# Six expert blocks split during the query products, and one one-hot comparison a group

## The chip, the cores and the metric

The kernel runs on one core of a Trainium2 chip. Its time is the device time of an execution in microseconds (us). Its engines are TensorE (PE), VectorE (DVE), ScalarE (ACT), GpSimd (POOL) and SyncE (SP), which here only issues loads. They run their own instruction streams and meet at semaphores.

## The reference

Two transformer blocks over 256 tokens of width 1024. The change is in the last part of the second, a PEER layer with 16384 experts:

```python
q = (xc @ w_query).reshape(PEER_TOKEN_CHUNK, PEER_HEADS, 2, PEER_HALF)
s1 = jnp.einsum('thd,hnd->thn', q[:, :, 0], sub_keys_1).astype(jnp.float32)
s2 = jnp.einsum('thd,hnd->thn', q[:, :, 1], sub_keys_2).astype(jnp.float32)
v1, i1 = lax.top_k(s1, PEER_TOPK)
v2, i2 = lax.top_k(s2, PEER_TOPK)
...
best, pos = lax.top_k(cand, PEER_TOPK)
idx = jnp.take_along_axis(cand_idx, pos, axis=-1)
g = jax.nn.softmax(best, axis=-1)
u = expert_u[idx]
act = jax.nn.gelu(jnp.einsum('td,thkd->thk', xc, u).astype(jnp.float32), approximate=False)
w = (g * act).astype(h.dtype)
return jnp.einsum('thk,thkd->td', w, expert_v[idx])
```

Each token picks 16 of 256 candidates in each of 8 heads, 128 experts in all.

## The kernel before, in words

All inputs and the result are f32. The last 224 tokens aren't gathered: the kernel multiplies them with every expert, in 64 blocks of 256 experts, applies the Gelu, multiplies by a gate that is zero where a token didn't pick the expert, and multiplies by `expert_v`, in 64 blocks again. The first 32 tokens go by gathers on POOL.

**Whole and split.** A product is either whole (`expert_in_whole`, f32 matmuls, L1281) or split. For a split one ACT writes the f16 high half of the scaled weights (`expert_hi`, L2898), DVE the f16 rest (`expert_lo`, L2263), and PE does three f16 matmuls for one (`three`, L674, L677, L680): high x high, high x low, low x high. `WHOLE = 3`: the first three blocks are whole, straight from the ring of load slots and the f32 activations in `HT`.

**Buffers.** Expert rows are loaded by SP into three slots of the ring in turn, 1 MB each; a slot is free again once the low half has been taken (or, for a whole block, once PE has used it). The halves have three buffers (`X`, `spare`, `HT`), so the high half of a block waits until PE is done with the block three earlier, and the low half follows it.

**The stages in order.** (1) The query products, eight of them, split (`split_hi`, `split_lo`; their outputs are evicted by ACT and DVE in turn). (2) A barrier, `phase(1)`: every engine but SP drains and waits for the others. (3) The sub-key products on PE (L1270, f32). (4) The expert blocks 0 to 63 on PE. Beside them DVE searches: `chosen` is one chain of 37 steps. For the first half of the tokens there are 8 steps of sub-key top-16 and 4 of candidates, then 6 of `name_slots`: one that makes numbers ready and lets ACT do the exponential of the gates, four of comparisons and sums in f16 (L2221 to L2229), and one that waits for ACT's exponential and normalises the gates (L2237 to L2241). Then come 8 steps of the second half, the eviction of the first half's slots, and the other 10. (5) From block `LATE = 26` on, one-hots: for a group of 8 tokens DVE builds one-hot matrices of the two slot numbers (L2275, L2276) and two products of them with the gates (L2278, L2280), PE multiplies them (L1317) between the matmuls of that block, and DVE and ACT weigh the answers (L2289, L2303, L2922). 28 groups are spread over the blocks 26 to 61 (`GATES_IN`). (6) The output products.

**What sets the order around the change.** The order is written out by hand. DVE's loop takes, for each block q from 3 on: the one-hots of a group that PE needs in block q+1; the low half of block q+2; so many steps of the search as `SEARCH[q]` says; the weighing of the group before. Eight steps come before the first low half, and two between the first two. ACT's loop takes for each block: its Gelu, at block `EXP_AFTER[t]` the exponential, the high half of block q+3, and its part of the gates. PE transposes the slots after the blocks `SLOTS_AFTER`. An engine runs its stream in order, so what is behind a waiting instruction waits too.

## Time and profile before

| | |
|---|---|
| three runs | 1282.33 us median, 1281.87 to 1283.48 |
| profiled execution | 1281.33 us, span 1280.0 us |
| PE busy | 1222.2 us, 95% |
| DVE busy | 1037.5 us, 81% |
| ACT busy | 641.9 us, 50% |
| POOL busy | 308.0 us, 24% |
| chain that ended last | PE 65%, DVE 21%, DMA 5%, issue 4%, ACT 4% |
| granted PE clock, mean | 0.994 |

"Busy" is the time in which an engine had an instruction running. The span is from the first to the last instruction, the execution's time a little more. The granted clock is the share of full speed that the chip allowed PE. "Idle before, <- X" names what ended the idle time in front of an instruction. The expert blocks start at about 634 us of the span, the output products at about 968 us.

### The profile page before, as it was taken

What the parts mean: (1) busy time and instruction counts of PE and PEld (TensorE: products, weight loads), DVE (VectorE), ACT (ScalarE), POOL (GpSimd) and SP (SyncE); (2) the same over time, 40 slices, a digit from 0 to 9 for tenths busy, and PEclk for the clock granted to TensorE, in tenths of its full rate; (3) what the DMA queues carried; (4) which work ended last, traced back from release to release, by engine and by line L of the source; (5) the groups of instructions that cost most, each with busy time, mean ns of one, the idle gap of its engine ahead of it and who ended that gap; (6) DMA issues with size and microseconds to landing.
All of it is one profiled execution on the core that took longest, in us unless ns stands there. A gap on an engine that the chain in (4) does not pass through costs nothing.

```text
span 1280.0 us, 26647 instructions
## 1 busy us (share of the span) xinstructions
PE 1222.2 (95%) x11350; PEld 1033.1 (81%) x11350; DVE 1037.5 (81%) x1640; ACT 641.9 (50%) x859; POOL 308.0 (24%) x202
## 2 busy tenths in 40 slices
PE   6899888999999999999999999999999999999997
PEld 5545674888844546648998899999999999999996
DVE  5865884899956776777499999999998888989884
ACT  5663231767635435646245455554445554445553
POOL 0322221154500000000102600000003656555640
PEclk9999998999999999999999999999999999999999
DMA  7530003755566322357165675555558999999981
GB/s 308 189 118 12 2 2 132 284 210 197 204 225 250 108 101 97 134 196 251 47 235 199 238 263 204 198 198 198 198 191 302 343 344 359 364 340 388 342 318 34
DMA packets 51350, 266.41 MB, mean 208 GB/s; under 512 B 5136, under 2 KB 5408, under 8 KB 32544
## 3 DMA queue, kind: packets, MB, share of 16 engines
q1 hardware_dynamic: 40192, 226.76, 49.3%
q0 software_dynamic: 10160, 35.96, 7.4%
q10 hardware_dynamic: 880, 1.99, 0.5%
q8 instruction: 90, 1.47, 0.5%
q14 instruction: 28, 0.23, 0.1%
HBM read 262.04 MB, written 2.10 MB: 206 GB/s over the span
## 4 chain that ended last, share of the span: by engine, by line
PE 65%; DVE 21%; DMA 5%; issue 4%; ACT 4%; ACTq 0%; POOL 0%; DVEq 0%; POOLq 0%
PE bank L674 18%; PE bank L677 18%; PE bank L680 18%; DMA arena<-in_expert_rows,arena 5%; PE bank L1103 2%; DVE X L2263 2%; DVE HT L2263 2%; DVE ring L2263 2%; PE bank L1317 2%; DVE arena L2316 1%; PE bank L754 1%; PE bank L1281 1%; DVE ring L1780 1%; PE bank L821 1%; PE bank L1270 1%
## 5 line engine op out<-in xcount | busy, mean ns | idle before, releaser
L674 PE MATMUL bank<-arena 128*128 128x256 f16 (+3 forms) x720 | 216.3, 307 | 0.6 <-DVE arena L1450 0.4
L677 PE MATMUL bank<-arena 128*128 128x256 f16 (+3 forms) x720 | 216.2, 307 | 0.0
L680 PE MATMUL bank<-arena 128*128 128x256 f16 (+3 forms) x720 | 216.1, 307 | 0.0
L1450 DVE SCALAR_TENSOR_TENSOR arena<-ring,arena 128x2048 f16<-128x2048 f32 (+1 forms) x59 | 133.8, 2273 | 31.8 <-ACT arena L2492 31.7
L3186 POOL DMA_INDIRECT arena<-in_expert_rows,arena x32 | 74.2, 2318 | 285.0 <-DVE arena L2316 283.9
L2492 ACT ACTIVATE arena<-ring 128x2048 f16<-128x2048 f32 (+1 forms) x59 | 111.2, 1891 | 28.9 <-PE bank L680 28.9
L2929 ACT CAST arena<-arena 128x448 f16<-128x448 f32 x64 | 36.0, 565 | 136.1 <-PE bank L680 133.7
L3186 POOL DMA_INDIRECT arena<-in_expert_v,arena x32 | 85.9, 2685 | 62.9 <-DVE arena L2334 54.2
L2263 DVE SCALAR_TENSOR_TENSOR HT<-ring,HT 128x2048 f16<-128x2048 f32 x41 | 93.8, 2287 | 8.0 <-ACT HT L2898 7.9
L680 PEld LDWEIGHTS bank<-arena 128*128 128x128 f16 x720 | 70.5, 98 | 36.8 <-issue 0.6
L674 PEld LDWEIGHTS bank<-arena 128*128 128x128 f16 x720 | 70.5, 98 | 36.7 <-issue 2.0
L2263 DVE SCALAR_TENSOR_TENSOR ring<-ring 128x2048 f16<-128x2048 f32 x42 | 96.1, 2287 | 3.2 <-ACT ring L2898 3.2
L677 PEld LDWEIGHTS bank<-arena 128*128 128x128 f16 x720 | 70.5, 98 | 34.8 <-issue 1.2
L2263 DVE SCALAR_TENSOR_TENSOR X<-ring,X 128x2048 f16<-128x2048 f32 x42 | 96.4, 2295 | 2.0 <-ACT X L2898 1.9
L674 PE MATMUL bank<-arena,ring 128*128 128x224 f16 x352 | 91.2, 259 | 2.2 <-DVE small L2307 2.2
L680 PE MATMUL bank<-arena,ring 128*128 128x224 f16 x352 | 91.2, 259 | 0.0
L677 PE MATMUL bank<-small,ring 128*128 128x224 f16 x352 | 91.2, 259 | 0.0
L3001 POOL TENSOR_TENSOR small<-small,cst 128x1 f32<-128x1 f32 (+3 forms) x16 | 18.9, 1179 | 300.1 <-DVE small L1404 300.1
L674 PE MATMUL bank<-arena,X 128*128 128x224 f16 x336 | 87.1, 259 | 1.6 <-DVE small L2307 1.6
L674 PE MATMUL bank<-cst,X 128*128 128x224 f16 x336 | 87.0, 259 | 0.7 <-DVE X L2263 0.7
L674 PE MATMUL bank<-cst,ring 128*128 128x224 f16 x320 | 82.8, 259 | 5.0 <-DVE ring L2263 5.0
L674 PE MATMUL bank<-arena,HT 128*128 128x224 f16 x336 | 87.1, 259 | 0.5 <-DVE small L2307 0.5
(382 smaller groups left out, 3713.2 us busy)
## 6 DMA issues: line engine op xcount, KB each, us to landing
ring<-in_expert_u SPq DMA_DIRECT2D x64, 1024.0 KB
ring<-in_expert_v SPq DMA_DIRECT2D x64, 1024.0 KB
ring<-in_w_in_n SPq DMA_DIRECT2D x24, 1024.0 KB, 4.7
ring<-in_w_up_t SPq DMA_DIRECT2D x22, 1024.0 KB, 5.0
ring<-in_w_down_n SPq DMA_DIRECT2D x11, 1024.0 KB, 4.8
ring<-in_w_out_n SPq DMA_DIRECT2D x8, 1024.0 KB, 4.7
ring<-in_w_query_t SPq DMA_DIRECT2D x8, 1024.0 KB, 4.8
ring<-in_w_in_t SPq DMA_DIRECT2D x3, 1024.0 KB
```

Of the source, the lines that this page charges most:

```text
L674: pe.matmul(out_, stat[0], mov[0], start=start, stop=False, skip_group_check=shared)
L677: pe.matmul(out_, stat[0], mov[1], start=False, stop=False, skip_group_check=shared)
L680: return pe.matmul(out_, stat[1], mov[0], start=False, stop=stop, skip_group_check=shared)
L754: tr = pe.transpose(b[0:rows, i * 128:(i + 1) * 128], src, ident)
L1103: mm = pe.matmul(b[:, :], m.MT[:, 4 * half + c, t * 128:(t + 1) * 128], piece[:, c, :], start=(half == 0 and c == 0), stop=(half == 1 and ...
L1317: mm = pe.matmul(b[:, i * 128:(i + 1) * 128], oh1[:, 2 * hf + i // 2, :, i % 2], oh2[:, part, 2 * hf + i // 2, :, i % 2], start=(part == 0 ...
L1450: nv.scalar_tensor_tensor(out=lo, in0=ld.slot(i), scalar=W_UP, in1=hi, op0=ALU.mult, op1=ALU.subtract).then_inc(s["split_lo"], 1)
L2263: nv.scalar_tensor_tensor(out=m.halves_l[kk], in0=ld.slot(i), scalar=W_UP, in1=m.halves_h[kk], op0=ALU.mult, op1=ALU.subtract).then_inc(s[ ...
L2492: na.activation(hi, ld.slot(i), ACT.Copy, scale=W_UP).then_inc(s["split_hi"], 1)
L2929: na.copy(m.Wh[n % 2][:, :, 0:NT], m.answers[:, 2 * n:2 * n + 2, :]).then_inc(s["w_hi"], 1)
L3001: ng.tensor_tensor(ap, ap, K(m, "half")[:, 0:n], ALU.pow).then_inc(s["rstd"], 1)
L3186: ng.indirect_dma_start(out=m.fetched[n % 3], out_offset=None, in_=k.d["expert_rows" if n < NG else "expert_v"], in_offset=bass.IndirectOf ...
```

## The change

Blocks 0 to 5 are no longer whole: all 64 blocks are split. The halves of the first six are taken during the query products (`EARLY_HI`, `EARLY_LO` give for each query product the blocks whose half ACT or DVE takes behind it). Blocks 0 to 3 have buffers of their own, blocks from 4 on three in turn (`k.halves`). DVE's loop now begins at block 0, without low halves of its own until block 6 (iteration 4). `SEARCH` gives two steps of the search to iterations 0 to 2 and one to each later one. The exponentials are after blocks 8 and 22 (before 6 and 20), the slots are turned after 13 and 26 (before 10 and 24), the groups lie in blocks 28 to 61 (before 26 to 61). The slot numbers are laid out as [pair of tokens][first or second number][token], so one comparison of 2048 elements makes both one-hots of a group where two of 1024 did.

```diff
@@ -33,13 +33,14 @@
 NT = S - NG
 NK = 128 // NG
 GROUPS = NT // 8
-WHOLE = 3
-LATE = 26
-SLOTS_AFTER = (10, 24)
-EXP_AFTER = (6, 20)
-GATES_IN = {LATE + 35 * g // (GROUPS - 1): g for g in range(GROUPS)}
-SEARCH = {3: 1, 4: 1, 5: 2, 6: 1, 7: 1, 8: 2, 9: 1, 10: 2, 11: 1, 12: 1, 13: 1, 14: 1, 15: 2, 16: 2, 17: 1, 18: 1,
-          19: 2, 20: 1, 21: 1, 22: 2}
+EARLY = 6
+LATE = 28
+EARLY_LO = {3: (0,), 4: (1,), 5: (2, 3, 4), 7: (5,)}
+EARLY_HI = {3: (0,), 4: (1, 2), 5: (3,), 6: (4, 5)}
+SLOTS_AFTER = (13, 26)
+EXP_AFTER = (8, 22)
+GATES_IN = {LATE + (61 - LATE) * g // (GROUPS - 1): g for g in range(GROUPS)}
+SEARCH = {**{q: 1 for q in range(64)}, 0: 2, 1: 2, 2: 2}
 
 
 
...
@@ -417,14 +418,16 @@
     m.late = [x_.rearrange("p (j n) -> p j n", j=2) for x_ in late]
     m.Wh, m.Wl = ([f16(x_[:, 256 * k:256 * (k + 1)], 2, 256) for k in range(2)]
                   for x_ in (t[:, 32768:33280], small[:, 512:1024]))
-    m.slots16 = f16(small[:, 512:1024], 4, 256)
+    m.slot_numbers = f16(small[:, 512:768], 128, 2, 2)
+    m.slot_gates = f16(small[:, 768:1024], 2, 256)
     m.iota2 = f16(m.cst[:, 128:256], 128, 2)
     x_ = m.X.rearrange("p t n -> p (t n)")
     ht = m.HT.rearrange("p c n -> p (c n)")
-    m.halves_h, m.halves_l = ([f16(b_[:, 1024 * i:1024 * (i + 1)]) for b_ in (x_, spare, ht)] for i in range(2))
+    first = [t[:, at:at + 2048] for at in (8704, 10752, 29696)] + [lent]
+    m.halves_h, m.halves_l = ([f16(b_[:, 1024 * i:1024 * (i + 1)]) for b_ in first + [ht, x_, spare]] for i in range(2))
     a = Arena(t, 32768, END)
-    m.oh1 = [f16(a.take(512), 4, 128, 2) for _ in range(2)]
-    m.oh2 = [f16(lent[:, 1024 * k:1024 * (k + 1)], 2, 4, 128, 2) for k in range(2)]
+    m.oh_lo = [f16(a.take(512), 4, 128, 2) for _ in range(2)]
+    m.oh = [f16(lent[:, 1024 * k:1024 * (k + 1)], 4, 2, 128, 2) for k in range(2)]
     g = Arena(t, 128 * NT, 32768)
     m.h_rows = g.take(1024)
     m.row_sums = m.h_rows
...
@@ -1271,23 +1274,13 @@
                                start=True, stop=True)
             mm.then_inc(ps.fill("sub", t, q4), 1)
 
-    def expert_in_whole(q):
-
-        w = ld.slot(ld.u[q]).rearrange("p (j c n) -> p j c n", j=2, c=8)
-        b = ps.take(pe, "u", q)
-        pe.wait_ge(*ld.landed(ld.u[q]))
-        for j in range(2):
-            for c in range(8):
-                mm = pe.matmul(b[:, j * 256:j * 256 + NT], w[:, j, c, :], HT[:, c, NG:256], start=(c == 0), stop=(c == 7))
-        mm.then_inc(ps.fill("u", q), 1)
-
     def expert_in(q):
 
-        kk = (q - WHOLE) % 3
+        kk = k.halves(q)
         w_h, w_l = (x_[kk].rearrange("p (j c n) -> p j c n", j=2, c=8) for x_ in (m.halves_h, m.halves_l))
         b = ps.take(pe, "u", q)
         between = gates(GATES_IN[q]) if q in GATES_IN else iter(())
-        pe.wait_ge(s["expert_lo"], q - WHOLE + 1)
+        pe.wait_ge(s["expert_lo"], q + 1)
         for j in range(2):
             for c in range(8):
                 mm = three(b[:, j * 256:j * 256 + NT], (w_h[:, j, c, :], w_l[:, j, c, :]),
...
@@ -1307,25 +1300,22 @@
 
     def gates(g):
 
-        oh1, oh2 = m.oh1[g % 2], m.oh2[g % 2]
+        oh, oh_lo = m.oh[g % 2], m.oh_lo[g % 2]
         for hf in range(2):
             b = ps.take(pe, "G", g, hf, evictions=2)
             if hf == 0:
                 pe.wait_ge(s["one_hots"], g + 1)
             for i in range(4):
                 for part in range(2):
-                    mm = pe.matmul(b[:, i * 128:(i + 1) * 128], oh1[:, 2 * hf + i // 2, :, i % 2],
-                                   oh2[:, part, 2 * hf + i // 2, :, i % 2],
+                    mov = oh_lo[:, 2 * hf + i // 2, :, i % 2] if part else oh[:, 2 * hf + i // 2, 1, :, i % 2]
+                    mm = pe.matmul(b[:, i * 128:(i + 1) * 128], oh[:, 2 * hf + i // 2, 0, :, i % 2], mov,
                                    start=(part == 0), stop=(part == 1))
                     if (i, part) == (3, 1):
                         mm.then_inc(ps.fill("G", g, hf), 1)
                     yield
 
     for q in range(64):
-        if q < WHOLE:
-            expert_in_whole(q)
-        else:
-            expert_in(q)
+        expert_in(q)
         if q in SLOTS_AFTER:
             slots(SLOTS_AFTER.index(q))
 
...
@@ -2139,6 +2129,13 @@
     split_lo(56)
     for c0 in (0, 4):
         lo_T(("merged_T", 1, c0), m.gh, m.gl, c0, 1)
+    def expert_lo(n):
+
+        i, kk = k.expert(n), k.halves(n)
+        nv.wait_ge(s["expert_hi"], n + 1)
+        nv.scalar_tensor_tensor(out=m.halves_l[kk], in0=ld.slot(i), scalar=W_UP, in1=m.halves_h[kk],
+                                op0=ALU.mult, op1=ALU.subtract).then_inc(s["expert_lo"], 1)
+
     added_and_normed("out2", 3, 57)
     for i in range(8):
         if i % 2:
@@ -2146,6 +2143,8 @@
                   ps.tile("query", i)[:, :].rearrange("p (k n) -> p k n", k=2), UN)
         if 61 + i < 65:
             split_lo(61 + i)
+        for n in EARLY_LO.get(i, ()):
+            expert_lo(n)
     phase(1)
 
     def top16(values, val, ix, spare):
...
@@ -2246,38 +2245,35 @@
         b = ps.tile("slots", t)
         sl_ = slice(t * 128, (t + 1) * 128)
         nv.wait_ge(*ps.full("slots", t))
-        nv.tensor_copy(m.slots16[:, 0:2, sl_], b[:, 0:256].rearrange("p (k n) -> p k n", k=2))
-        c = step(nv.tensor_scalar(m.slots16[:, 2, sl_], b[:, 256:384], G_UP, None, ALU.mult))
+        nv.tensor_copy(m.slot_numbers[:, 64 * t:64 * (t + 1)].rearrange("p b k n -> p k b n"),
+                       b[:, 0:256].rearrange("p (k b n) -> p k b n", k=2, n=2))
+        c = step(nv.tensor_scalar(m.slot_gates[:, 0, sl_], b[:, 256:384], G_UP, None, ALU.mult))
         after(c)
-        nv.scalar_tensor_tensor(out=m.slots16[:, 3, sl_], in0=b[:, 256:384], scalar=G_UP, in1=m.slots16[:, 2, sl_],
+        nv.scalar_tensor_tensor(out=m.slot_gates[:, 1, sl_], in0=b[:, 256:384], scalar=G_UP, in1=m.slot_gates[:, 0, sl_],
                                 op0=ALU.mult, op1=ALU.subtract).then_inc(ps.empty("slots", t), 1)
         yield
 
     second, naming = choose(1), [name_slots(0), name_slots(1)]
     chosen = all_of(choose(0), naming[0], itertools.islice(second, 8), slots_evicted(0), second, naming[1])
 
-    def expert_lo(n):
-
-        i, kk = k.expert(n), n % 3
-        nv.wait_ge(s["expert_hi"], n + 1)
-        nv.scalar_tensor_tensor(out=m.halves_l[kk], in0=ld.slot(i), scalar=W_UP, in1=m.halves_h[kk],
-                                op0=ALU.mult, op1=ALU.subtract).then_inc(s["expert_lo"], 1)
-
     def one_hots(g):
-        t0, oh1, oh2 = NG + 8 * g, m.oh1[g % 2], m.oh2[g % 2]
-        shape = [128, 4, 128, 2]
-        numbers = m.iota2.unsqueeze(1).broadcast_to(shape)
-        of = [m.slots16[:, i, t0:t0 + 8].rearrange("p (b n) -> p b n", b=4).unsqueeze(2).broadcast_to(shape)
-              for i in range(4)]
+        t0, oh, oh_lo = NG + 8 * g, m.oh[g % 2], m.oh_lo[g % 2]
+
+        def gates(part, pairs):
+            of = m.slot_gates[:, part, t0:t0 + 2 * pairs].rearrange("p (b n) -> p b n", n=2)
+            return of.unsqueeze(2).broadcast_to([128, pairs, 128, 2])
+
         nv.wait_ge(*ps.free("slots", t0 // 128))
         if g >= 2:
             nv.wait_ge(*ps.full("G", g - 2, 1))
-        c = step(nv.tensor_tensor(oh2[:, 0], numbers, of[1], ALU.is_equal))
-        nv.tensor_tensor(oh1, numbers, of[0], ALU.is_equal)
+        shape = [128, 8, 128, 2]
+        numbers = m.slot_numbers[:, t0 // 2:t0 // 2 + 4].rearrange("p b k n -> p (b k) n")
+        c = step(nv.tensor_tensor(oh.rearrange("p b k a n -> p (b k) a n"), m.iota2.unsqueeze(1).broadcast_to(shape),
+                                  numbers.unsqueeze(2).broadcast_to(shape), ALU.is_equal))
         after(c)
-        c = step(nv.tensor_tensor(oh2[:, 1], oh2[:, 0], of[3], ALU.mult))
+        c = step(nv.tensor_tensor(oh_lo, oh[:, :, 1], gates(1, 4), ALU.mult))
         after(c)
-        nv.tensor_tensor(oh2[:, 0], oh2[:, 0], of[2], ALU.mult).then_inc(s["one_hots"], 1)
+        nv.tensor_tensor(oh[:, 0:4, 1], oh[:, 0:4, 1], gates(0, 4), ALU.mult).then_inc(s["one_hots"], 1)
 
     def weigh(g):
 
...
@@ -2352,19 +2348,16 @@
                             op1=ALU.min).then_inc(s["iota"], 1)
     for _ in range(8):
         next(chosen)
-    expert_lo(0)
     nv.wait_ge(s["iota"], 2)
-    for _ in range(2):
-        next(chosen)
-    expert_lo(1)
-    for q in range(WHOLE, 64):
+    for q in range(64):
         if q == SLOTS_AFTER[1] + 1:
             next(slots_evicted(1))
         if q + 1 in GATES_IN:
             one_hots(GATES_IN[q + 1])
-        expert_lo(q + 2 - WHOLE)
+        if q + 2 >= EARLY:
+            expert_lo(q + 2)
         for _ in range(SEARCH.get(q, 0)):
-            next(chosen)
+            next(chosen, None)
         if q - 1 in GATES_IN:
             weigh(GATES_IN[q - 1])
         if q == 63:
...
@@ -2871,6 +2864,23 @@
         split_hi(j)
     for c0 in (0, 4):
         hi_T(("merged_T", 1, c0), m.gh, c0, 1)
+    def expert_hi(n):
+        i, kk = k.expert(n), k.halves(n)
+        na.wait_ge(*ld.landed(i))
+        if n == 3:
+            na.wait_ge(s["split_lo"], 65)
+        elif n == 4:
+            na.wait_ge(s["h_split"], 12)
+        elif n == 5:
+            na.wait_ge(s["x_kept"], 32)
+        elif n == 6:
+            na.wait_ge(*ps.full("sub", 1, 3))
+        elif 7 <= n < 67:
+            na.wait_ge(*ps.full("u", n - 3))
+        elif n >= 67:
+            na.wait_ge(s["v_done"], n - 66)
+        na.activation(m.halves_h[kk], ld.slot(i), ACT.Copy, scale=W_UP).then_inc(s["expert_hi"], 1)
+
     added_and_normed("out2", 3, 57)
     for i in range(8):
         if i % 2 == 0:
@@ -2878,30 +2888,19 @@
                   ps.tile("query", i)[:, :].rearrange("p (k n) -> p k n", k=2), UN)
         if 61 + i < 65:
             split_hi(61 + i, ps.full("query", i))
+        for n in EARLY_HI.get(i, ()):
+            expert_hi(n)
     phase(1)
     for t in range(2):
         for q4 in range(4):
             use = ("sub", t, q4)
             evict(use, m.sl[t][:, 4 * q4:4 * q4 + 4, :], four(ps.tile(*use)[:, :]))
 
-    def expert_hi(n):
-        i, kk = k.expert(n), n % 3
-        na.wait_ge(*ld.landed(i))
-        if n == 0:
-            na.wait_ge(s["x_kept"], 32)
-        elif n == 2:
-            na.wait_ge(*ps.full("u", WHOLE - 1))
-        elif 3 <= n < 67 - WHOLE:
-            na.wait_ge(*ps.full("u", n - 3 + WHOLE))
-        elif n >= 67 - WHOLE:
-            na.wait_ge(s["v_done"], n - 66 + WHOLE)
-        na.activation(m.halves_h[kk], ld.slot(i), ACT.Copy, scale=W_UP).then_inc(s["expert_hi"], 1)
-
     def gelu(q):
 
         n = k.gated(q)
         src = ps.tile("u", q)[:, :].rearrange("p (j n) -> p j n", j=2)
-        scale = 1.0 if q < WHOLE else UN
+        scale = UN
         na.wait_ge(*ps.full("u", q))
         if n:
             if q - LATE >= 2:
...
@@ -2939,7 +2938,10 @@
             if q == EXP_AFTER[t]:
                 na.wait_ge(s["gate_in"], t + 1)
                 na.activation(m.slot_gate[t], m.slot_gate[t], ACT.Exp).then_inc(s["gate_exp"], 1)
-        expert_hi(q + 3 - WHOLE)
+        if q == 0:
+            expert_hi(EARLY)
+        if q + 3 > EARLY:
+            expert_hi(q + 3)
         if q in GATES_IN:
             keep_gates(GATES_IN[q])
 
...
@@ -3202,8 +3204,7 @@
     read += [ps.full("out", g, 1) for g in range(2)]
     read += [(s["split_lo"], j + 1) for j in range(65)]
     read += [ps.full("sub", 1, 3)]
-    read += [ps.full("u", q) if q < WHOLE else (s["expert_lo"], q - WHOLE + 1) for q in range(64)]
-    read += [(s["expert_lo"], 64 - WHOLE + q + 1) for q in range(64)]
+    read += [(s["expert_lo"], n + 1) for n in range(128)]
     for i, src in enumerate(ld.src):
         if i == ld.at["w_in_n"]:
             sp.dma_start(m.cst[:, 576:NCONST], k.d["consts"][:, 576:NCONST]).then_inc(s["rest_landed"], 16)
...
@@ -3275,7 +3276,11 @@
         return (k.s["proj_half"], (j - 2) // 2 + 1) if j % 2 == 0 else k.ps.full("proj", (j - 2) // 2, 1)
 
     def expert(n):
-        return k.ld.u[n + WHOLE] if n < 64 - WHOLE else k.ld.v[n - 64 + WHOLE]
+        return k.ld.u[n] if n < 64 else k.ld.v[n - 64]
+
+    def halves(n):
+
+        return n if n < 4 else 4 + (n - 4) % 3
 
     def answered(g):
 
@@ -3288,6 +3293,7 @@
     k.kept = nc.dram_tensor("x_kept", (2, 128, D), F32, kind="Internal").ap()
     k.split_load, k.split_buffer = split_load, split_buffer
     k.first_load, k.first_buffer, k.first_read = first_load, first_buffer, first_read
+    k.halves = halves
     k.expert, k.answered, k.gated = expert, answered, gated
     tensor_program(k)
     vector_program(k)
...
```

The rest of the diff is the same renumbering in the output products (`64 - WHOLE + q` becomes `64 + q`, the buffer `k.halves(64 + q)`).

## Rows read from the trace of the kernel before

**Rows 1.** waits of PE, 626 to 760 us: us in total, times, longest

```profile
PE bank L674 <- DVE ring L2263: 5.0, 3, 2.3
```

**Rows 2.** waits of PE, 760 to 1262 us

```profile
PE bank L674 <- DVE small L2307: 4.4, 6, 1.2
```

**Rows 3.** line 1281's matmuls: ns min/median/max, first and last start

```profile
L1281 PE MATMUL bank<-HT,ring x96: 352/352/356, 634.5 to 652.4; 128*128 128x224 f32 x96
```

**Rows 4.** timeline of ACT, 750 to 770 us: start us, us, instruction

```profile
757.68 0.54 ACT L2912 ACTIVATE arena<-bank 128x448 f32<-128x448 f32 x1 [2.26 <-PE bank L680]
762.28 0.54 ACT L2912 ACTIVATE arena<-bank 128x448 f32<-128x448 f32 x1 [2.26 <-PE bank L680]
767.21 0.55 ACT L2912 ACTIVATE arena<-bank 128x448 f32<-128x448 f32 x1 [2.59 <-PE bank L680]
```

**Rows 5.** timelines of ACT, DVE and PE at the end of the query products

```profile
621.17 0.60 ACT L2455 ACTIVATE arena<-bank 128x512 f32<-128x512 f32 x1 [9.88 <-PE bank L680]
...
626.41 0.69 DVE L1413 TENSOR_SCALAR arena<-bank 128x512 f32<-128x512 f32 x1 [9.79 <-PE bank L680]
...
627.25 0.57 PE L1270 MATMUL bank<-ring,arena 128*128 128x128 f32 x3 [0.88 <-DVEq L1399]
```

**Rows 6.** DMA issues: KB each, median us to landing

```profile
ring<-in_w_query_t SPq DMA_DIRECT2D x8, 1024.0 KB, 4.8
```

**Rows 7.** timeline of DVE through the search

```profile
629.09 0.49 DVE L2152 MAX8 arena<-arena 128x8 f32<-128x128 f32 x2 [1.24 <-ACT arena L2453]
...
680.96 1.22 DVE L2221 TENSOR_TENSOR arena<-cst,arena 128x2048 f16<-128x2048 f16 x1
682.22 1.23 DVE L2224 TENSOR_TENSOR arena<-arena 128x2048 f16<-128x2048 f16 x1
683.36 2.28 DVE L2263 SCALAR_TENSOR_TENSOR ring<-ring 128x2048 f16<-128x2048 f32 x1
685.56 0.68 DVE L2227 TENSOR_TENSOR arena<-arena 128x1024 f16<-128x1024 f16 x1
...
687.74 0.27 DVE L2237 TENSOR_REDUCE arena<-arena 128x8 f32<-128x128 f32 x1
...
688.49 2.29 DVE L2263 SCALAR_TENSOR_TENSOR HT<-ring,HT 128x2048 f16<-128x2048 f32 x1
```

**Rows 8.** waits of DVE, 626 to 760 us

```profile
DVE HT L2263 <- ACT HT L2898: 2.4, 1, 2.4
...
DVE X L2263 <- ACT X L2898: 0.5, 1, 0.5
```

**Rows 9.** timeline of ACT at the first exponential

```profile
671.42 0.54 ACT L2912 ACTIVATE arena<-bank 128x448 f32<-128x448 f32 x1 [2.26 <-PE bank L680]
...
673.28 0.31 ACT L2941 ACTIVATE arena<-arena 128x128 f32<-128x128 f32 x1
```

**Rows 10.** timeline of DVE in the gates

```profile
764.59 0.68 DVE L2275 TENSOR_TENSOR ring<-cst,small 128x1024 f16<-128x1024 f16 x1
...
765.79 0.68 DVE L2278 TENSOR_TENSOR ring<-ring,small 128x1024 f16<-128x1024 f16 x1
...
767.11 2.29 DVE L2263 SCALAR_TENSOR_TENSOR X<-ring,X 128x2048 f16<-128x2048 f32 x1
...
912.28 1.06 DVE L2289 SCALAR_TENSOR_TENSOR arena<-bank,arena 128x408 f32<-128x408 f32 x2
```

**Rows 11.** windows: length; busy us of PE, PEld, DVE, ACT, POOL; clock; DMA share; GB/s

```profile
64.00:96.00 32.00, 29.72 (x239) 15.66 (x239) 19.73 (x32) 22.26 (x30) 7.87 (x10) 0.95 0.33 118
192.00:224.00 32.00, 27.19 (x75) 13.55 (x75) 12.92 (x26) 4.85 (x9) 5.00 (x4) 0.89 0.34 132
905.00:925.00 20.00, 20.00 (x229) 20.00 (x228) 19.52 (x25) 10.42 (x18) 0.00 (x0) 1.00 0.53 191
```

**Rows 12.** timeline of PE: first matmul after two stalls

```profile
63.74 1.09 PE L754 MATMUL bank<-cst,arena 128*128 128x128 f32 x4 [2.78 <-DVE arena L1671]
...
197.64 1.09 PE L754 MATMUL bank<-cst,HT 128*128 128x128 f32 x4 [4.81 <-issue]
```

More of the change, by code:

```diff
@@ L1334, in expert_out @@
     def expert_out(q, banks):
-        kk = (64 - WHOLE + q) % 3
+        kk = k.halves(64 + q)
         w_h, w_l = (x_[kk].rearrange("p (j c n) -> p j c n", j=2, c=8) for x_ in (m.halves_h, m.halves_l))
@@ L1347, in expert_out_ready @@
     def expert_out_ready(q):
-        pe.wait_ge(s["expert_lo"], 64 - WHOLE + q + 1)
+        pe.wait_ge(s["expert_lo"], 64 + q + 1)
         pe.wait_ge(s["w_lo"], q + 1)
@@ L2382, in vector_program @@
         if q + 2 < 64:
-            expert_lo(64 - WHOLE + q + 2)
+            expert_lo(64 + q + 2)
             w_lo(q + 2)
@@ L2950, in scalar_program @@
         if q + 3 < 64:
-            expert_hi(64 - WHOLE + q + 3)
+            expert_hi(64 + q + 3)
         if 64 + q == ROW_GELU:
```

## Prediction

> **What bounds the kernel now.** I read the waits first, then the timelines of DVE and ACT around them, then busy time by windows. TensorE (PE) sets the end, with one soft stretch. From the start of the expert blocks to 760 us it waits on the low-half split of DVE; the largest line is three waits of 5.0 us in total [rows 1]. From 760 us to the end of the experts the only wait that counts is 4.4 us on w_lo [rows 2]. So a block of expert products costs its matmuls, unless the low half is late. Three prices follow.
> - A whole (f32) block: 96 matmuls (32 a block), from 634.5 to 652.4 + 0.35 = 652.7 us [rows 3]: 6.05 us a block.
> - A split (f16) block: the Gelus that follow two blocks stand at 757.68 and 762.28 us [rows 4]: 4.60 us. The next one, at 767.21, is 4.93 later: a block and a turn of the slots, 0.33 us.
> - The stalls: from 652.7 us to the end of block 25 at 767.2 us [rows 3, 4] are 114.5 us, for 23 split blocks (105.8) and two turns (0.7). PE stood 8.0 us.
>
> **The change, part by part.** I go to the end of block 25 first. What comes behind is the same 38 blocks and 28 groups.
>
> *Three blocks whole to split:* 3 x (6.05 - 4.60) = 4.4 us less PE work.
>
> *Six splits in the query products.* ACT stood 9.88 us and DVE 9.79 us for PE late in that stage [rows 5], so five of the six pairs (about 1.9 us on ACT, 2.2 on DVE each) lie beside PE work. A ring load lands 4.8 us after its issue [rows 6]; loads 3, 4 and 5 follow the low halves of 0, 1 and 2, from about 612 us on, so load 5 is there by about 624 us and its high half is done by 627. The sixth low half isn't hidden: it stands on DVE behind the eviction of query 7, which runs from 626.41 to 627.1 us, and ahead of DVE's barrier. That barrier releases PE at 627.25 us today [rows 5]. All engines start the next phase one low half, 2.2 us, later (the split at 683.36 us hands over at 685.56 [rows 7]). Bounds: 2.2 us, and 3.5 if load 5 shares its bandwidth with load 6. I take 2.2. PE's queue of queries is not touched; behind the barrier wait the sub-key products, DVE's search and POOL's copies, all moved alike.
>
> *Block 6.* Block 0 starts at 634.5 + 2.2 = 636.7 us, and block 5 ends 27.6 us later, at 664.3. DVE starts its search at 629.09 + 2.2 = 631.3 us [rows 7]. In the loop, the low half of block 6 comes behind 15 steps of the search, in iteration 4. Today the same 15 steps, one more (1.26 + 1.14 = 2.40 us, 680.96 to 683.36), seven low halves and two waits on ACT (2.4 and 0.5 us [rows 8]) fill 629.09 to 683.36 us [rows 7]: 54.27 - 2.4 - 7 x 2.2 - 2.9 = 33.6 us for the 15. So the low half ends at 631.3 + 33.6 + 2.2 = 667.1 us, and PE stands 2.8 us. No cover: the search holds DVE.
>
> *The exponential moves from block 6 to block 8, and what waits for it moves the other way.* The 18th step of the search normalises the gates, and it waits for ACT's exponential. Today it is called in iteration 8 and the exponential follows the Gelu of block 6, so it never waits. With two steps in iterations 0 to 2 and one from then on, it is called in iteration 6, while the exponential follows the Gelu of block 8. The low half of block 9 is behind that step on DVE. Low halves 7 and 8 are issued by then (671.7 and 676.1 us), so PE runs blocks 6 to 8 from 667.1 to 680.9 us. Then in a row: Gelu and exponential, 671.42 to 673.28 + 0.31 us today [rows 9], 2.2 us; the three gate operations 687.74 to 688.49 us [rows 7], 0.8 us; the low half, 2.2 us. Block 9 starts at 686.1 us. PE stands 5.2 us. This wait is in the program, not in a guess of durations; only its size moves, by some tenths.
>
> *Blocks 9 to 25.* A low half (2.2) and the longest step (2.4) are 4.6 us, a block's time: PE doesn't wait again. 17 blocks and a turn are 78.5 us: block 25 ends at 764.6 us; the second turn, 0.3 us, now comes after block 26. So 764.9 against 767.2: 2.3 us earlier. The ledger gives the same: -4.4 - 8.0 + 2.2 + 2.8 + 5.2 = -2.2 us. I take -2.2.
>
> *The second exponential* (block 22, its step in iteration 25), the slots' evictions (iterations 15 and 27) and the numbers' new layout: each wait is over when DVE gets there, since the low half issued just before already needed a later block. 0 us.
>
> *One comparison for two.* Two comparisons of 1024 elements take 764.59 to 765.79, 1.20 us [rows 10]; an operation of 2048 elements of the same broadcast kind hands over to one that depends on it after 1.26 us [rows 7]. So 0.06 us more a group, since the second comparison used to hide the wait between the first and the multiplication. Bounds: 0.1 us less and 0.3 more a group, if the blocks with gaps in the other operand cost something.
>
> The Trainium skill (VectorE: DVE Perf Modes, section on the TRN2 errata) charges each SBUF operation a fixed latency of 58 cycles, or about 150 as it measured, so one instruction fewer in 28 groups would free an estimated 1.7 to 4.4 us of DVE. The rows speak against it here: overlapped instructions don't pay it, a dependent one does. By the page the term of the next paragraph would be about 0 and the sum 1.2 us lower.
>
> *Groups packed closer.* 28 groups go into blocks 28 to 61, not 26 to 61: 0.82 a block against 0.78. A group costs DVE 2.52 us of one-hots and 1.06 of weighing late on [rows 10]; 0.046 groups x 3.6 + 0.8 x 0.06 = 0.21 us a block more. DVE is busy 19.52 of 20 us at 905 to 925 us, with PE at 20.00 [rows 11]: 0.13 us a block free. The deficit of 0.08 us a block first eats DVE's lead and then meets PE in the last ten or so blocks of the gates. Bounds: 0, if the lead of two blocks holds, and 34 x 0.08 = 2.7 us. I take 1.2.
>
> *PE's clock.* This kernel's rows show the granted clock fall to the lower level (1.2 GHz) after PE stood 2.78 us, and after 4.81 us [rows 12]; the stretches around them have 0.95 and 0.89 of 32 us [rows 11], so 1.6 and 3.5 us of full speed were lost. The new stall of 5.2 us is longer than both. PE is dense behind it: I take 1.6 us for it. For the stall of 2.8 us I take nothing, since the stalls of up to 2.3 us in this stage kept a full clock. Bounds for both together: 0 and 5.1 us.
>
> *The output products* from block 64 on keep their order, buffers and gathers: the 4.4 us of [rows 2] move with the rest.
>
> **Sum.** -2.2 + 1.2 + 1.6 = +0.6 us. On the profiled execution (1281.33 us, span 1280.0) that is 1281.9 us. The median of the runs is 1.0 us above that execution, so the forecast is 1282.33 + 0.6 = 1282.9 us. A measurement of this kernel tells about 0.2%, 2.6 us, from no change: below 1279.8 is faster, above 1284.9 slower.
>
> **Rivals.**
> 1. *Slower: the clock.* Both new stalls, at block 6 and at block 9, let the clock fall, for 1.6 and 3.5 us: -2.2 + 1.2 + 5.1 = +4.1, 1286.4 us. For: the falls after 2.78 and 4.81 us. Against: the longer loss was in a stretch of thin PE work. It decides from 3.6 us of lost clock on. Chance 0.20.
> 2. *The covers hold:* no fall of the clock and no late DVE stall: -2.2, 1280.1 us; with 0.5 us from a cheaper comparison 1279.6. For: DVE's lead, and PE's full clock in this stage today. Chance 0.20, half of it past the faster bound.
> 3. *The gate step doesn't stop DVE:* without that stall and its clock, -2.2 - 5.2 + 1.2 = -6.2, 1276.1 us. For: only that I miscount the steps. Against: today's timeline, where the step's operations stand just where this count puts them (687.74 us, behind the low half of iteration 8, block 10). Chance 0.07.
> 4. *The merged comparison loses its rate:* at half the elements a cycle it takes 1.2 us more a group, DVE binds all gate blocks, and about 28 us are added: 1310 us. Against: 2048 elements of this broadcast kind ran in 1.23 us [rows 7]. Chance 0.03.
>
> The forecast itself has 0.50, with a range of its own of 1280.5 to 1284.7 us. Faster: 0.10 (rival 2) + 0.07 + 0.03 of the likeliest's tail = 0.20. Slower: 0.15 of rival 1, 0.03 of rival 4, 0.04 of tail = 0.22. Same: 0.58. The range reaches over rivals 1 and 2 and leaves 3 and 4 out: 1278.6 to 1286.4 us.
>
> **What the changed profile would show.** The first sub-key matmul at 629.4 us; 288 f16 matmuls for blocks 0 to 5 and no f32 expert ones; PE waiting on DVE for 2 to 3 us at about 664 us and for 5 us at about 681 us, the second with DVE waiting on ACT's exponential, and nothing of the sort from there to 760; block 25's Gelu at 764.6 us, or 766.2 with the clock below full behind 686 us; one 2048-element comparison of 1.2 us a group; waits of PE on one-hots of about 1 us in all above 900 us. I am wrong if PE's gap at 681 us is missing or over 7 us, if a second stretch stalls it, or if the barrier moves by more than 3.5 us.

## The result: 0.3% slower, and the profile after

The changed kernel takes 1287.59 us (median of 6 runs, 1283.71 to 1288.75); the kernel before took 1282.66 us beside it (6 runs, 1281.14 to 1284.91). The ratio is 1.0031, 95% interval 1.0018 to 1.0045: 4 to 5 us slower, more than the 0.2% that can be told from no change. The forecast was 1282.9 us, with a range of 1278.6 to 1286.4 us. The changed kernel was measured once more, in a later comparison: 1.0042.

The profiled execution took 1288.63 us, span 1287.3; before, 1281.33 and 1280.0. The page's second part, of the changed kernel, has PE and its clock by fortieths of the span (32.2 us each):

```profile
PE   6899898999999999999998999999999999999997
PEclk9999998999999999999998999999999999999999
```

The stage of the change is slices 20 to 24 (counted from 1). One digit of PEclk is lower there, the 22nd. The waits say why. PE of the changed kernel, 620 to 770 us (us in total, times, longest):

```profile
PE bank L677 <- DVE ring L2136: 8.2, 2, 5.4
PE bank L1273 <- DVEq L1389: 3.0, 1, 3.0
```

Before, beside the three waits of [rows 1], the same stretch has

```profile
PE bank L674 <- DVE HT L2263: 1.2, 1, 1.2
PE bank L674 <- DVE X L2263: 0.7, 1, 0.7
```

So five soft waits on low halves, 6.9 us in all and the longest 2.3 us, have become two, 2.8 and 5.4 us, and the wait at the barrier grew from 0.9 [rows 5] to 3.0 us. DVE of the same kernel around these waits (start, us, instruction, idle before it):

```profile
626.25 2.28 DVE L2136 SCALAR_TENSOR_TENSOR X<-ring,X 128x2048 f16<-128x2048 f32 x1
...
665.43 2.28 DVE L2136 SCALAR_TENSOR_TENSOR ring<-ring 128x2048 f16<-128x2048 f32 x1
...
685.72 0.28 DVE L2236 TENSOR_REDUCE arena<-arena 128x8 f32<-128x128 f32 x1 [9.16 <-ACT arena L2940]
...
686.27 0.29 DVE L2240 TENSOR_TENSOR arena<-arena 128x128 f32<-128x128 f32 x1
686.48 2.28 DVE L2136 SCALAR_TENSOR_TENSOR ring<-ring 128x2048 f16<-128x2048 f32 x1
```

The first row is block 5's low half ahead of the barrier. The second is block 6's: done at 667.7 us. The last three are of the gate step and block 9's low half, with DVE idle for 9.16 us until the exponential. ACT of the same kernel (the 0.5 us rows are the Gelus that close a block):

```profile
642.09 0.54 ACT L2911 ACTIVATE arena<-bank 128x448 f32<-128x448 f32 x1 [2.71 <-PE bank L683]
...
674.32 0.55 ACT L2911 ACTIVATE arena<-bank 128x448 f32<-128x448 f32 x1 [6.89 <-PE bank L683]
...
683.52 0.54 ACT L2911 ACTIVATE arena<-bank 128x448 f32<-128x448 f32 x1 [2.26 <-PE bank L683]
684.08 1.28 ACT L2940 ACT_TABLE_LOAD   x1
685.38 0.31 ACT L2940 ACTIVATE arena<-arena 128x128 f32<-128x128 f32 x1
...
695.71 0.55 ACT L2911 ACTIVATE arena<-bank 128x448 f32<-128x448 f32 x1 [6.92 <-PE bank L683]
...
769.63 0.55 ACT L2911 ACTIVATE arena<-bank 128x448 f32<-128x448 f32 x1 [2.26 <-PE bank L683]
```

These are blocks 0, 6, 8, 9 and 25. Block 5's Gelu stands at 665.09 us, five blocks of 4.60 behind block 0's. Block 6 then took 9.23 us, though PE waited only 2.8; block 9 took 12.19 us, though it waited 5.4. So 9.23 - 4.60 - 2.8 = 1.8 us and 12.19 - 4.60 - 5.4 = 2.2 us are no wait and no extra work. The granted clock fell there. Windows of the changed kernel (length; busy us of PE, PEld, DVE, ACT, POOL; clock; DMA share; GB/s):

```profile
626.00:632.00 6.00, 3.37 (x17) 3.37 (x18) 3.68 (x9) 0.59 (x1) 2.57 (x5) 0.72 0.87 281
632.00:666.00 34.00, 33.05 (x337) 32.79 (x336) 33.55 (x204) 12.62 (x17) 3.99 (x16) 1.00 0.17 44
666.00:676.00 10.00, 8.14 (x68) 7.43 (x69) 9.93 (x7) 3.11 (x3) 0.00 (x0) 0.83 0.55 189
676.00:684.00 8.00, 7.48 (x79) 7.23 (x76) 0.55 (x2) 3.49 (x4) 0.00 (x0) 1.00 0.44 160
684.00:698.00 14.00, 9.09 (x74) 8.25 (x75) 12.21 (x40) 7.03 (x7) 8.60 (x12) 0.76 0.44 152
706.00:762.00 56.00, 56.00 (x587) 55.99 (x585) 52.70 (x158) 30.79 (x28) 20.36 (x17) 1.00 0.70 258
```

A clock of 0.72 over 6 us, 0.83 over 10 and 0.76 over 14 mean 3.4, 3.4 and 6.7 us at the lower level (half speed, 1.2 GHz). Each begins in or just behind one of the three waits. The kernel before had 1.00 in all of this stage. From 706 to 762 us PE waits for nothing.

The ledger at block 25: 769.63 against 767.21 us [rows 4], 2.4 us later, where the forecast had block 25 at 764.6 us, 2.6 earlier, or at 766.2 with its clock term. From there to block 63's Gelu it is 204.0 us (to 973.67) against 200.8 (before's stands at 968.04), 3.2 us more. The output products add 1.7, up to the end of the span: w_lo waits are 5.6 us, before 4.4 [rows 2]. PE, 770 to 1270 us:

```profile
PE bank L677 <- DVE small L2303: 5.6, 8, 1.1
PE bank L1311 <- DVE ring L2276: 2.5, 4, 0.8
```

The second line is PE waiting for one-hots. Before, that wait was

```profile
PE bank L1317 <- DVE ring L2280: 0.2, 1, 0.2
```

### The profile page after: what moved, and what is told of

Read it like the earlier page. It is cut to its first block, busy times and chain, and to the rows that moved or that the text cites. A ratio compares the mean times of both kernels' runs of the same rounds, so it can differ in the third digit from the quotient of the medians.

```text
span 1287.3 us, 26714 instructions
## 1 busy us (share of the span) xinstructions
PE 1222.7 (95%) x11398; PEld 1032.0 (80%) x11398; DVE 1045.1 (81%) x1613; ACT 646.8 (50%) x860; POOL 311.5 (24%) x202
## 4 chain that ended last, share of the span: by engine, by line
PE 63%; DVE 21%; DMA 6%; issue 5%; ACT 4%; DVEq 0%; ACTq 0%; POOL 0%; POOLq 0%
PE bank L677 18%; PE bank L683 18%; PE bank L680 18%; DMA arena<-in_expert_rows,arena 4%; DVE HT L2136 2%; PE bank L1106 2%; DVE ring L2136 2%; DVE ring L2271 2%; DVE X L2136 2%; DMA ring<-in_expert_v 1%; PE bank L757 1%; DVE arena L2285 1%; DVE arena L2312 1%; DVE ring L1770 1%; DVE arena L2274 1%
## 5 line engine op out<-in xcount | busy, mean ns | idle before, releaser
L2136 DVE SCALAR_TENSOR_TENSOR X<-ring,X 128x2048 f16<-128x2048 f32 x41 | 93.7, 2285 | 5.8 <-ACT X L2882 5.8
L677 PE MATMUL bank<-cst,ring 128*128 128x224 f16 x336 | 88.7, 264 | 8.2 <-DVE ring L2136 8.2
L677 PE MATMUL bank<-arena,HT 128*128 128x224 f16 x352 | 91.2, 259 | 2.2 <-DVE small L2303 2.2
L683 PE MATMUL bank<-arena,HT 128*128 128x224 f16 x352 | 91.2, 259 | 0.0
L680 PE MATMUL bank<-small,HT 128*128 128x224 f16 x352 | 91.2, 259 | 0.0
L680 PE MATMUL bank<-cst,ring 128*128 128x224 f16 x336 | 88.7, 264 | 0.0
L683 PE MATMUL bank<-cst,ring 128*128 128x224 f16 x336 | 88.6, 264 | 0.0
```

The source lines that it names most:

```text
L677: pe.matmul(out_, stat[0], mov[0], start=start, stop=False, skip_group_check=shared)
L680: pe.matmul(out_, stat[0], mov[1], start=False, stop=False, skip_group_check=shared)
L683: return pe.matmul(out_, stat[1], mov[0], start=False, stop=stop, skip_group_check=shared)
L2136: nv.scalar_tensor_tensor(out=m.halves_l[kk], in0=ld.slot(i), scalar=W_UP, in1=m.halves_h[kk], op0=ALU.mult, op1=ALU.subtract).then_inc(s[ ...
```

## The experiments

All ratios are to the kernel before, measured on the same chip. The runs stand in three groups, one chip each. Only the group of the second fill, the last low half and the groups up to block 62 has the changed kernel beside it; elsewhere a difference to it is one of two ratios, uncertain by some 0.1 to 0.2%. Single profiles differ from medians by up to 3 us here, so an effect is read in the profile at the block where it arises, and in the median as a whole.

**The exponential where the search needs it.**

```diff
-EXP_AFTER = (8, 22)
+EXP_AFTER = (5, 22)
```

> The changed kernel with the first exponential after block 5 instead of block 8; nothing else. Theory (stalls and clock): the wait of 5.4 us in front of block 9 and the 2.2 us of half-speed matmuls behind it are gone, the Gelu of block 25 moves from 769.6 to about 762 us, and the kernel takes 1287.6 - 7.6 = 1280.0 us. Rival (DVE binds the search anyway): DVE's work up to block 25 hardly fits, so PE waits for later low halves instead, the Gelu of block 25 stays near 769 and the time within 2 us of 1287.6.

Measured: 1280.85 us, 0.9990 (0.9981 to 0.9999); against the changed kernel 0.41% less, some 5.3 us (the theory had 7.6; the rival is out). Waits of its PE, 620 to 770 us, and three windows:

```profile
PE bank L1273 <- DVEq L1389: 3.0, 1, 3.0
PE bank L677 <- DVE ring L2136: 1.8, 1, 1.8
```

```profile
626.00:632.00 6.00, 3.15 (x18) 3.15 (x19) 4.44 (x13) 0.68 (x2) 2.57 (x5) 0.81 0.85 264
...
666.00:676.00 10.00, 8.68 (x91) 8.65 (x92) 9.93 (x9) 7.21 (x7) 0.00 (x0) 1.00 0.58 211
...
684.00:698.00 14.00, 14.00 (x149) 14.00 (x147) 14.00 (x55) 7.03 (x6) 7.42 (x6) 1.00 0.65 226
```

Block 9's wait is gone and its fall of the clock with it: block 9's Gelu stands at 685.91 us, four blocks of 4.60 behind block 5's and 2.0 us more. That is 9.8 us earlier than in the changed kernel, 7.6 of them at block 9 (5.4 wait, 2.2 clock); the other 2.2 is block 6, whose wait is 1.8 us this time and keeps the full clock. The order of two instructions on two engines was the dearest part of the change: 7.6 us in the profile, 5.3 by the ratios.

**The waits kept, the clock held up.** Matmuls whose results are thrown away run in PE's three waits (24, 29 and 56 of them), so that PE is busy there.

```diff
+    idle_work(first_sub, 24)
...
+        idle_work(b, {6: 29, 9: 56}.get(q, 0))
```

> The changed kernel with throw-away matmuls of 224 columns on PE ahead of its three new waits: 24 behind PE's own drain at the barrier, 29 ahead of block 6, 56 ahead of block 9 (2.2, 2.7 and 5.2 us at full speed), each into the bank that is used next. No wait is shortened. Theory (the clock is a cost of its own): the granted clock stays at 1.00 from 600 to 760 us, and what half speed cost behind the three waits (1.6 + 1.8 + 2.2 us by the changed profile) comes back: 1287.6 - 5.6 = 1282.0 us. Rival (the clock is only a symptom, DVE sets when blocks can start): blocks 7 and 10 wait for their low halves instead, the gain is under 1.5 us: 1286 to 1288 us.

Measured: 1285.16 us, 1.0033 (1.0022 to 1.0044). The theory's number was missed. The clock was full from 600 to 760 us and block 25 came at 765.26 us, 4.4 earlier than in the changed kernel's profile, but the ratio is no lower than its 1.0031. A fill that outlasts its wait isn't the reason, though the next expectation says so for block 6. PE, the first matmul of that block:

```profile
667.12 0.27 PE L677 MATMUL bank<-cst,ring 128*128 128x224 f16 x1 [0.42 <-DVE ring L2145]
```

PE still waited 0.4 us behind the fill there. The changed kernel had not been run on this chip, so the two ratios are not a close comparison. The fill was run again, with smaller fills, on a chip with the changed kernel beside it:

```diff
+    idle_work(first_sub, 22)
...
+        idle_work(b, {6: 17, 9: 54}.get(q, 0))
```

> Throw-away matmuls in the three waits again, but fewer, so that they end with the waits: 22 at the barrier, 17 ahead of block 6, 54 ahead of block 9 (2.1, 1.6 and 5.0 us at full speed; the first try's 29 ahead of block 6 outlasted a wait of 1.8 us). Theory (the half clock is a cost of its own): with the clock at 1.00 through 600 to 760 us it takes 3.5 to 5.5 us less than the changed kernel on the same chip. Rival (the extra work on PE brings a fall of the clock or a delay somewhere else, and the half clock is no separate cost): within 1.5 us of the changed kernel, as the first try's median was beside that of two comparisons.

> The changed kernel once more, unchanged, so that the next three stand beside it on one chip. Both theories: a ratio to the kernel before of 1.002 to 1.005, some 4 us slower.

Measured on one chip: the changed kernel 1287.57 us, 1.0042 (1.0026 to 1.0057), with the fill 1284.88 us, 1.0017 (1.0006 to 1.0029): 2.7 us less, below the theory's 3.5 and above the rival's 1.5. The two intervals overlap by 0.03%. The smaller fills changed nothing else: the Gelus of blocks 6, 9 and 25 stand within 0.02 us of the first fill's. Yet the two ratios, 1.0033 and 1.0017, differ by 2 us, which shows how far a ratio of one group can be trusted beside that of another. Two windows of the changed kernel's second profile, then of the one with the fill:

```profile
666.00:674.00 8.00, 5.27 (x55) 5.24 (x56) 7.93 (x7) 2.81 (x3) 0.00 (x0) 1.00 0.41 132
684.00:694.00 10.00, 5.87 (x32) 4.83 (x33) 9.00 (x32) 3.96 (x4) 6.34 (x10) 0.66 0.36 120
```

```profile
626.00:632.00 6.00, 5.35 (x49) 5.10 (x50) 4.60 (x14) 1.29 (x3) 2.57 (x5) 1.00 0.85 262
...
684.00:698.00 14.00, 13.83 (x145) 13.50 (x143) 14.00 (x53) 6.97 (x6) 8.85 (x13) 1.00 0.52 179
```

In the first pair block 6 waited 2.8 us as in the first profile, and the clock did not fall. The fall after 2.8 us is a matter of the execution; the one after 5.4 us stood both times, and cost 3.0 us this time. With the fill the clock is 1.00 from 600 to 760 us and block 25 is 4.4 us earlier than in the second profile too (765.25 against 769.70). The mean clock of the whole execution was 0.988 or 0.989 in all six runs of the changed kernel and 0.991 to 0.994 in the twelve with the fill, so the falls are not peculiar to the profiled execution. The clock is a cause in its own right: 4.4 us in a pair of profiles, 2.7 in the medians.

**Two comparisons again**, on the new layout.

```diff
-        c = step(nv.tensor_tensor(oh.rearrange("p b k a n -> p (b k) a n"), ...
+        for kth in (1, 0):
+            ins = nv.tensor_tensor(oh[:, :, kth], m.iota2.unsqueeze(1).broadcast_to(shape), of, ALU.is_equal)
```

> The changed kernel with two comparisons of 1024 elements a group again, in the new layout. Theory (the merged comparison exposes the wait for its result): a group's one-hots take 2.52 instead of 2.59 us, PE's waits on one-hots above 900 us fall from 2.5 to about 1.7 us, the time by 0.8 us, too little to measure. Rival (a fixed cost for each instruction, which the merging saves): one-hots take 0.06 to 0.16 us more a group, DVE loses 1.7 to 4.4 us in the gate blocks and PE 1 to 3 us of it: 1288.6 to 1290.6 us.

Measured: 1285.24 us, 1.0029 (1.0018 to 1.0039). DVE in a group of the changed kernel, then of this one:

```profile
866.37 1.22 DVE L2271 TENSOR_TENSOR ring<-cst,small 128x2048 f16<-128x2048 f16 x1
867.62 0.69 DVE L2274 TENSOR_TENSOR arena<-ring,small 128x1024 f16<-128x1024 f16 x1
```

```profile
864.05 1.29 DVE L2274 TENSOR_TENSOR ring<-cst,small 128x1024 f16<-128x1024 f16 x2
865.25 0.68 DVE L2278 TENSOR_TENSOR arena<-ring,small 128x1024 f16<-128x1024 f16 x1
```

One comparison holds the next instruction off for 1.25 us, two for 1.20: that instruction started at 865.25 us, before the second of the two comparisons ended (864.05 + 1.29 = 865.34), because it needs only the first. PE's waits on one-hots fall from 2.5 to 1.5 us, and blocks 25 to 63 from 204.0 to 203.0 us. In the profile merging costs about 1 us up to block 63; the medians, of two groups, can't show so little. In the output products this profile has one more fall of the clock, behind a wait of 2.3 us:

```profile
1038.15 0.26 PE L677 MATMUL bank<-arena,ring 128*128 128x224 f16 x1 [2.27 <-DVE small L2307]
1038.00:1044.00 6.00, 5.85 (x44) 5.24 (x45) 6.00 (x8) 0.30 (x1) 3.73 (x3) 0.72 0.82 290
```

The fixed latency that the Trainium skill (VectorE: DVE Perf Modes, the section on the TRN2 errata) charges each SBUF operation would make two comparisons the dearer way; these rows show the reverse.

**The late gates alone**, in the kernel before.

```diff
-LATE = 26
-GATES_IN = {LATE + 35 * g // (GROUPS - 1): g for g in range(GROUPS)}
+LATE = 28
+GATES_IN = {LATE + 33 * g // (GROUPS - 1): g for g in range(GROUPS)}
```

> The kernel before, with its 28 groups in blocks 28 to 61 instead of 26 to 61, all else as it was (three whole blocks, two comparisons). Theory (the closer packing makes DVE late): PE's waits on one-hots rise from 0.2 to about 1.5 us, the kernel before plus 1.3 us. Rival (the late waits of the changed kernel come from its start, from the lead that DVE lacks after the search): 0.2 us of waits as before, plus 0 to 0.3 us.

Measured: 1284.97 us, 1.0013 (1.0003 to 1.0022), 1.7 us; the theory had 1.3 and the rival is out. One-hot waits go from 0.2 to 1.5 us, blocks 25 to 63 take 202.7 us against 200.8. So of the 3.2 us by which this stretch is longer in the changed kernel 1.9 are the packing, 1.0 the merged comparison and 0.3 the turn of the slots that now lies in it. Spreading the groups one block further in the changed kernel was the obvious mending:

```diff
-GATES_IN = {LATE + (61 - LATE) * g // (GROUPS - 1): g for g in range(GROUPS)}
+GATES_IN = {LATE + (62 - LATE) * g // (GROUPS - 1): g for g in range(GROUPS)}
```

> The changed kernel with its 28 groups in blocks 28 to 62 instead of 28 to 61. Theory (the closer packing makes DVE late in the last blocks with gates): PE's waits on one-hots fall from 2.5 to about 1.5 us, 1 us less in all. Rival (they come from the single blocks' own length, the weighing of 488 columns, not from the density): 2.5 us of waits as before, or more, since the last group now stands beside the first two w_lo: up to 1 us more.

Measured: 1290.59 us, 1.0066 (1.0053 to 1.0080), 3.0 us worse: the theory is refuted. One-hot waits fell to 1.3 us, but the last group now meets the first w_lo. PE, 970 to 1000 us, and the window:

```profile
PE bank L677 <- DVE small L2303: 2.7, 1, 2.7
```

```profile
970.00:980.00 10.00, 7.27 (x60) 6.48 (x59) 9.01 (x12) 4.17 (x7) 0.00 (x0) 0.84 0.86 323
```

A wait of 2.7 us, and a clock of 0.84 behind it (the changed kernel has 1.00 there). In this kernel the denser packing up to block 61 is the cheaper of the two.

**The last low half behind the barrier.**

```diff
-EARLY_LO = {3: (0,), 4: (1,), 5: (2, 3, 4), 7: (5,)}
+EARLY_LO = {3: (0,), 4: (1,), 5: (2, 3, 4)}
     phase(1)
+    expert_lo(5)
```

> The changed kernel with the low half of block 5 behind the barrier instead of ahead of it. Theory (it holds the barrier, and half a clock follows the longer wait): PE's wait at the barrier falls from 3.0 to 0.9 us, the clock stays full there, the first block starts 3.5 us earlier; DVE stands 2.2 us there for ACT's first eviction, so its search starts no later. 1287.6 - 3.5 = 1284.1 us, or 3.5 us less than the changed kernel beside it. Rival (DVE's chain to block 9 sets the time, and it is only moved): DVE starts its search later against the barrier by what it loses, and the gain is under 1.5 us.

Measured: 1286.47 us, 1.0032 (1.0019 to 1.0044), 1.1 us less than the changed kernel; the rival is right. Its windows:

```profile
626.00:632.00 6.00, 5.58 (x50) 5.61 (x51) 5.76 (x23) 2.92 (x5) 2.56 (x5) 1.00 1.00 288
...
666.00:676.00 10.00, 10.00 (x84) 9.19 (x83) 8.38 (x7) 2.34 (x2) 0.00 (x0) 0.78 0.64 226
```

The barrier wait is 0.9 us and its fall of the clock is gone, and block 0 ends 3.7 us earlier (638.44). But block 6's low half hangs on DVE's chain of search and low halves, not on PE: it waits 4.4 us now, with the longer fall behind it:

```profile
665.75 0.35 PE L677 MATMUL bank<-cst,ring 128*128 128x224 f16 x1 [4.35 <-DVE ring L2136]
```

Two of the 3.7 us are left at block 25 (767.74). Together with the exponential moved:

> The changed kernel with the exponential after block 5 and the low half of block 5 behind the barrier; the merged comparison and the place of block 6's low half stay. Theory (behind the barrier DVE's chain sets blocks 6 to 25, and PE's earlier start only lengthens its waits): it gains over the changed kernel what the exponential gives, 6 us, and 1 to 2 us from DVE's search starting earlier: the kernel before less 2 to 3 us. Rival (PE's start sets the time): 6 + 3.5 us, the kernel before less 5 us, as with all remedies together.

Measured: 1279.29 us, 0.9973 (0.9959 to 0.9986), between both theories' numbers. Block 6 waited 4.2 us and its passage cost 2.5 us more by the clock; block 25 ended at 761.13 us, later than with the exponential moved alone (759.84), though the ratio is 0.2% lower. The two ratios are of two groups and their intervals overlap, so whether the low half's new place adds anything here isn't shown.

**The exponential's order alone**, in the kernel before:

```diff
-EXP_AFTER = (6, 20)
+EXP_AFTER = (10, 20)
```

> The kernel before, with its first exponential after block 10 instead of block 6; nothing else. The gate step, called in iteration 8, then waits for ACT as it does in the changed kernel. Theory (that order alone costs the stall and, behind it, the half clock): PE stands 5.2 us in front of block 11 and runs some 2.2 us longer behind it at half clock; DVE's later lateness stays. The kernel before plus 7.5 us: 1290.2 us. Rival (the stall takes the place of the waits of 8 us that DVE caused there anyway): plus 2 us at most, 1284.7 us.

Measured: 1288.55 us, 1.0044 (1.0030 to 1.0058): 5.8 us, near the 7.5 expected, and the rival's 2 is out. Waits of its PE in this stage:

```profile
PE bank L674 <- DVE ring L2263: 3.5, 2, 2.3
PE bank L1303 <- DVE arena L2241: 3.2, 1, 3.2
PE bank L674 <- DVE HT L2263: 1.6, 1, 1.6
```

```profile
684.00:698.00 14.00, 9.15 (x93) 8.62 (x91) 8.35 (x11) 9.18 (x8) 2.19 (x5) 0.93 0.38 141
698.00:706.00 8.00, 8.00 (x60) 7.11 (x59) 8.00 (x43) 0.94 (x2) 4.66 (x8) 0.70 0.71 249
```

The stall is in two pieces: 3.2 us in front of the turn of the slots, which waits for the gate step, and 1.6 in front of block 11, whose low half is behind that step. The clock falls with it (0.93 of 14 us and 0.70 of 8 lose 3.4 us of full speed, 6.8 us at half). The two waits on the ring are elsewhere, 1.2 us early in the stage and 2.3 us later on. PE and a window of this kernel, then of the kernel before at the same wait:

```profile
740.27 0.29 PE L674 MATMUL bank<-cst,ring 128*128 128x224 f16 x1 [2.31 <-DVE ring L2263]
738.00:746.00 8.00, 5.73 (x43) 5.12 (x44) 8.00 (x32) 2.34 (x2) 2.93 (x1) 0.79 0.84 290
```

```profile
733.31 0.26 PE L674 MATMUL bank<-cst,ring 128*128 128x224 f16 x1 [2.31 <-DVE ring L2263]
730.00:738.00 8.00, 5.69 (x61) 5.47 (x58) 8.00 (x31) 2.34 (x2) 3.67 (x2) 1.00 0.81 272
```

The same wait of 2.31 us had a full clock behind it before and 3.4 us of half clock here; that block took 1.5 us longer. So the order of the exponential costs as much in a kernel that has nothing else of the change, but part of what this run lost is a second fall of the clock, behind a wait that was there anyway.

**Everything that paid, together:** the exponential after block 5, block 5's low half behind the barrier, block 6's one step of the search earlier, and two comparisons.

```diff
-EXP_AFTER = (8, 22)
+EXP_AFTER = (5, 22)
...
+        if q == 3:
+            expert_lo(6)
+        if q + 2 > EARLY:
...
```

> All remedies together: exponential after block 5, the low half of block 5 behind the barrier (where DVE stands 2.2 us for ACT's first eviction), the low half of block 6 one search step earlier, two comparisons. Theory: 7.6 us from the exponential, 2.2 us of barrier and 1.6 us of its half clock, 1.8 us of the half clock at block 6 (its stall of 2.8 us is divided over blocks 6 and 7, under 2.3 us each), 0.8 us from the comparisons: 1287.6 - 14.0 = 1273.6 us. Rival (DVE binds the search): DVE's sum of work up to block 27 is as before and only waits that were PE's alone come back: 1278 to 1282 us.

Measured: 1276.86 us, 0.9963 (0.9949 to 0.9976): faster than before by 0.24 to 0.51% and than the changed kernel by about 0.7%. The forecast of 1273.6 was too low; the rival's 1278 to 1282 too high. PE, 620 to 770 us:

```profile
PE bank L677 <- DVE ring L2136: 2.3, 1, 2.3
PE bank L677 <- DVE HT L2136: 1.8, 1, 1.8
PE bank L1273 <- DVEq L1389: 0.9, 1, 0.9
```

The wait before block 6 is split over blocks 6 and 7, neither is over 2.3 us, and the clock is full through the stage in this profile; after waits of 2.3 us it fell in two other runs, so that part may be luck. Block 25 ends at 758.58 us, 8.6 before the kernel before; 961.58 against 968.04 us at block 63. The rest is given back by the late gates (203.0 us for that stretch) and w_lo (6.2 us).

## Why the prediction was wrong

Step by step, with the forecast first:

- *Barrier, +2.2:* right. The first sub-key matmul starts at 628.63 us, 1.4 later; DVE's eviction of query 7 ahead of it, where only the execution differs, was 0.8 us early (625.64 us; 626.50 in the second profile).
- *Three blocks whole to split, 4.60 each:* right. Blocks 0 to 5 stand 4.60 apart.
- *Block 6, 2.8:* right, in size and place; other executions of this chain had 1.8 us.
- *Block 9 waits for the exponential, 5.2:* right, 5.4. The whole chain is where the count of steps put it.
- *No further wait to 760 us:* right.
- *The clock, 1.6 for one stall:* **this is the step that failed.** Three falls cost 5.4 us in the profile: 1.4 at the sub-key products (8.66 us from first to expert product, 7.22 before), 1.8 at block 6, 2.2 at block 9. Three separate errors are in it. The wait at the barrier was priced as a delay and never as a stall of PE, though 0.9 + 2.2 = 3.1 us was over the 2.78 us after which [rows 12] showed a fall. Block 6's 2.8 us was given zero because this stage had stood 2.3 us; the sample nearer in length was the other one, and even 2.3 us is no safe length (the kernel before with its exponential after block 10, and the run with two comparisons). And block 9's fall was priced at 1.6 us though its stall was longer than the one that had lost 3.5; it cost 2.2 and 3.0 us in the two profiles. Rival 1 had two of the three falls, at 5.1 us together where they cost 4.0; its chance of 0.20 was too small, and with the third its own number would have been over 1286.4.
- *Late gates, 1.2:* right in kind, mis-sized: 2.9 (1.9 packing, 1.0 comparison). The bound of 2.7 held both parts, since the comparison's 0.06 us a group was in the rate, and the 2.9 lie just above it. The comparison's own price was right (a group's one-hots take 2.59 us merged and 2.53 with two comparisons); what failed is the 1.2 taken between the bounds, for a lead of DVE that was used up sooner.
- *Output products unchanged:* 1.7 us longer in this pair. Over all profiles block 63 to the end is 312.0 to 314.3 us (the longest with the fall behind 2.3 us in it), so this is not settled as an effect of the change.

By terms: forecast +0.6; clock +3.8, gates +1.7 and output +1.7, less 0.8 upstream, give +7.0, against +7.3 in the pair of profiles. The medians are 4.9 us apart, less than the profiles. In them the fill gave back 2.7 us for all falls together, only 1.1 more than the forecast had for the clock, and the late gates alone cost 1.7. With the 1.0 of the comparison that makes 0.6 + 1.1 + 1.5 = 3.2 us and leaves 1.7 of the 4.9 without a term; the fill's 2.7 is itself uncertain by about 2 us. So the profiles show which terms failed, and the medians don't settle how the miss divides between them. That the forecast of block 25 was near without the falls (765.25 us with the fill, 764.6 forecast) says that the waits and the work were counted right; the clock and the gates were not.

What stays open: why the clock fell after 2.8 us in one execution and not in the next, and after 2.3 us in two profiles of five. No single wait of up to 2.0 us from the barrier on had a fall behind it.

## What to carry to other kernels

When work is moved ahead of a phase, follow each producer whose consumer moves the other way: ACT's exponential went two blocks later and DVE's use of it two iterations earlier, and in a queue that runs in order the consumer takes all behind it along. Price each stall of PE twice, as time and as the clock behind it, a barrier's too; a stall of 4.2 us before one block had a fall behind it that cost 2.5 us, and 2.3 and 1.8 us before two blocks had none in the one profile that has them. Starting the bound engine 3.7 us earlier gained 1.1 us in the medians, since the engine that feeds it wasn't earlier.
